# Two transformer blocks in one kernel: the last expert's result taken over after the overflow branch, bias rows read with a skewed pitch, and the w1·w3 product ahead of a remainder

### What is the reference?

```python
# first block, layer 1: experts, then the final norm
x = x + moe_swiglu(rms_norm(x, norm_ffn_g[1]), router_w, router_b, moe_w1, moe_w3, moe_w2)
x = rms_norm(x, final_norm_g)
# second block
x = x + 0.5 * swiglu_2(rmsnorm(x, ffn1_norm), ffn1_w1, ffn1_w3, ffn1_w2)
h = rmsnorm(x, mix_norm)
x = x + hybrid_mixer(h, ...)          # h @ w_in, then attention
x = x + 0.5 * swiglu_2(rmsnorm(x, ffn2_norm), ffn2_w1, ffn2_w3, ffn2_w2)

def swiglu_2(x, w1, w3, w2):
    return (jax.nn.silu(x @ w1) * (x @ w3)) @ w2

def dilated_group_attention(q, k, v, bias_tab, dilation, half):
    ...
    bias = bias_tab[t5_bucket(rel_steps * dilation)].transpose(2, 0, 1)
    scores = scores + bias.astype(jnp.float32)      # depends on key minus query alone
```

### What was edited?

The experts' last result isn't taken over ahead of the branch. Each engine now goes into the branch when it has finished its part of the last expert's weights; ScalarE's and VectorE's steps on the result (`results_high`, `results_low`), TensorE's product back to the tokens (`last_combine`) and VectorE's additions (`last_combined`) stand behind it. If the branch is taken, they are done in it first. The quarters of x are now released one by one to the squares of the final norm (`x_ready`), where one semaphore `moe_done` stood. `y_hi` lies at another address.

The three table products for the bias rows come between `hidden(1)` and `second(1)`, where they stood ahead of `hidden(1)`; ScalarE stores each row group 8 times. SyncE, ahead of the load of the unit `kd 0` and after the end of `second(1)`, reads them into `bias` with 16 transfers: transfer b fills partitions b, b+16, ..., the 8 partitions take one copy each, and the pitch from copy to copy is 16 elements short. So the reversed order comes from addresses, and the 24 products with the reversed identity and ScalarE's 24 copies are gone. ScalarE and VectorE now cut one half for the projections ahead of the mixer's norm and two behind its root or norm, where all three stood ahead.

In the experts' loop, VectorE's product of w1 and w3 stands ahead of the remainder of the half six ahead; it stood behind it.

```diff
@@ -233,17 +233,14 @@
         p.out("comb", j)
     p.out("nsum", N_FINAL1)
     p.out("nsum", N_FFN1B)
+
+    def ffn_b(f):
+        p.ffn(f, {w: f"ffn{f}_{w}_2" for w in ("w1", "w3", "w2")}, FF2)
+
+    ffn_b(1)
     for g in range(GROUPS):
         p.out("brow", g)
-
-    def ffn_b(f):
-        p.ffn(f, {w: f"ffn{f}_{w}_2" for w in ("w1", "w3", "w2")}, FF2)
-
-    ffn_b(1)
-    for h in range(GROUPS * HA):
-        if h == BIAS_NORM:
-            p.out("nsum", N_MIXB)
-        p.out("bias", h)
+    p.out("nsum", N_MIXB)
     for kind, n, at in (("qd", 6, 0), ("kd", 6, 6), ("vd", 6, 12)):
         for j in range(n):
             p.unit("w_in_2", at + j, kind, j)
...
@@ -468,7 +463,7 @@
         Pall_r = part_at(12288, 14592).rearrange("p (m s) -> p m s", m=TT)
         Pall = Pall_r.bitcast(F32)
         GT_r = part_at(14592, 16896)
-        y_hi, y_lo = part_at(28720, 29744), part_at(5120, 6144)
+        y_hi, y_lo = part_at(7168, 8192), part_at(5120, 6144)
         FFN = [split_memory(FF1, 21504, hid, mix_1), split_memory(FF2, 4096, hid2, mix_2),
                split_memory(FF2, 4096, hid2, mix_2)]
 
...
@@ -504,7 +499,7 @@
         O = [ctx.enter_context(nc.psum_tensor(f"O{n}", [P, 512], F32)) for n in range(NB)]
         S = ctx.enter_context(nc.psum_tensor("S", [P, 4, 512], F32))
         S2 = S[:, :, :].rearrange("p b c -> p (b c)")
-        brow_dram = nc.dram_tensor("bias_rows", [GROUPS * HA, 512], F32, kind="Internal").ap()
+        brow_dram = nc.dram_tensor("bias_rows", [P // SKEW, GROUPS * HA, 512], F32, kind="Internal").ap()
 
 
         loaded = [sem(f"slot{n}_loaded") for n in range(NS)]
...
@@ -650,7 +644,8 @@
             if n == N_MIX0:
                 eng.wait_ge(small_loaded, SMALL * 16)
             elif n == N_FINAL1:
-                eng.wait_ge(moe_done, 1)
+                o = main.last_comb(quarter)
+                eng.wait_ge(bank_free[o % NB], o // NB + 1)
             elif n == N_FFN1B:
                 eng.wait_ge(h_ready, 8 * N_FINAL1 + 2 * quarter + 2)
             elif n in MIXER_BEFORE:
...
@@ -678,6 +673,8 @@
             def bring(first, last):
                 for u in range(first, last):
                     array, index = plan.units[u]
+                    if u == plan.u["kd", 0]:
+                        skewed_bias()
                     if u >= NS and plan.released[u - NS] is None:
                         split_off(main, EXPERTS - 1, u - NS - plan.moe_u - (EXPERTS - 1) * MOE_UNITS)
                     elif u >= NS:
...
@@ -685,6 +682,15 @@
                         how, count = plan.released[u - NS]
                         sp.wait_ge(RELEASES[how], count)
                     sp.dma_start(ring[:, u % NS, :], a[array][index]).then_inc(loaded[u % NS], 16)
+
+            def skewed_bias():
+
+                sp.wait_ge(rows_stored, 16 * GROUPS)
+                sp.wait_ge(acc_units, FF1 + EXPERTS * FF1 + FF2)
+                for b in range(SKEW):
+                    rows_ = bass.AP(tensor=brow_dram.tensor, offset=P - 1 - b,
+                                    ap=[[GROUPS * HA * 512 - SKEW, P // SKEW], [512, GROUPS * HA], [1, 384]])
+                    sp.dma_start(bias[b:P:SKEW, :, :], rows_).then_inc(bias_loaded, 16)
 
             def expert_unit(x, e, i):
 
...
@@ -1256,58 +1262,43 @@
                     o = x.first_xg(j)
                     pe.wait_ge(x.bank_free[o % NB], o // NB + 1)
 
-            def last_combine(x):
-                pe.wait_ge(x.y_ready, 2 * (EXPERTS + x.before))
+            def last_combine(x, o, y_count):
                 for j in range(4):
-                    o = x.last_comb(j)
-                    pe.wait_ge(x.bank_free[o % NB], o // NB)
-                    product_of_slots(O[o % NB], j, slice(EXPERTS * T, (EXPERTS + 1) * T)).then_inc(x.bank_full, 1)
-
-            def combined(x):
-
-                for q in range(4):
-                    o = x.last_comb(q)
-                    pe.wait_ge(x.bank_free[o % NB], o // NB + 1)
+                    pe.wait_ge(x.y_ready, y_count - 1 + j // 2)
+                    if (o + j) // NB:
+                        pe.wait_ge(x.bank_free[(o + j) % NB], (o + j) // NB)
+                    product_of_slots(O[(o + j) % NB], j, slice(EXPERTS * T, (EXPERTS + 1) * T)).then_inc(x.bank_full, 1)
 
             first_gather(main, 1)
             seen[0] = plan.moe_o
             first_gathered(main)
             for e in range(EXPERTS):
                 expert(main, e)
-            last_combine(main)
-            seen[0] = plan.o["comb", 3] + 1
 
             pe.wait_ge(routed, 1)
             with pe.If(pe.value_load(flag[0:1, 0:1], min_val=0, max_val=1) != 0):
-                combined(main)
+                last_combine(again, 0, 2)
                 first_gather(again, 2)
-                gate_rows(again, 2, 2)
+                gate_rows(again, 6, 2)
                 gates_of_slots(again, 2)
                 pe.wait_ge(slot_gates_ready, 2)
                 first_gathered(again)
                 with pe.Fori(0, EXPERTS) as e:
                     expert(again, e)
-                last_combine(again)
-                combined(again)
+            last_combine(main, main.last_comb(0), 2 * EXPERTS)
+            seen[0] = plan.o["comb", 3] + 1
             norm_sum(N_FINAL1)
             norm_sum(N_FFN1B)
 
 
+            hidden(1)
             pe.wait_ge(table_loaded, 16)
             for g in range(GROUPS):
-                bank("brow", g)
-                pe.matmul(O[plan.o["brow", g] % NB][0:HA, :], btab[:, g * HA:(g + 1) * HA], onehot[:, g, :],
-                          start=True, stop=True).then_inc(bank_full, 1)
-            hidden(1)
+                b = bank("brow", g)
+                pe.matmul(b[0:HA, :], btab[:, g * HA:(g + 1) * HA], onehot[:, g, :], start=True, stop=True)\
+                  .then_inc(bank_full, 1)
             second(1)
-
-            for h in range(GROUPS * HA):
-                if h == BIAS_NORM:
-                    norm_sum(N_MIXB)
-                b = bank("bias", h)
-                if h % HA == 0:
-                    pe.wait_ge(rows_loaded[h // HA], 16)
-                pe.matmul(b[:, 0:384], flip, brevs[h // HA][:, h % HA, :], start=True, stop=True).then_inc(bank_full, 1)
+            norm_sum(N_MIXB)
             for kind in ("qd", "kd", "vd"):
                 for j in range(6):
                     from_parts((kind, j), dil, X_DIL if (kind, j) == ("qd", 0) else None)
...
@@ -1418,11 +1409,24 @@
                         if h < end:
                             split_high(h)
                     j = i // 2
+                    if f == 1 and i == 2 * x["ff"] + 1:
+                        bias_rows()
                     if i < 2 * x["ff"] and i % 2 == 0:
                         if j >= 4:
                             evacuated(act, "w3", f, j - 4)
                         b = filled(act, "w1", f, j)
                         act.activation(silu_tmp[:, j % 4, :], b[:, :], ACT.Silu).then_inc(freed("w1", f, j), 1)
+
+            def bias_rows():
+
+                for g in range(GROUPS):
+                    copy(brow[:, g, :], lambda b: b[0:HA, :], "brow", g)
+                for g in range(GROUPS):
+                    evacuated(act, "brow", g)
+                    copies = bass.AP(tensor=brow_dram.tensor, offset=g * HA * 512,
+                                     ap=[[512, HA], [GROUPS * HA * 512, P // SKEW], [1, 512]])
+                    act.dma_start(copies, brow[:, g, :].unsqueeze(1).broadcast_to((HA, P // SKEW, 512)))\
+                       .then_inc(rows_stored, 16)
 
             def exps(s):
 
...
@@ -1643,11 +1647,15 @@
                         turned_high(x, e, n - 1)
                     if name == "moe_w2" and n == FC - 3:
                         turned_high(x, e, FC - 1)
-                act.wait_ge(x.acc_units, e * FF1 + x.acc + FF1)
-                act.wait_ge(slot_gates_ready, 1 + x.before)
+                if not last:
+                    act.wait_ge(x.acc_units, e * FF1 + x.acc + FF1)
+                    results_high(x, e, 1 + x.before)
+
+            def results_high(x, e, gates):
+                act.wait_ge(slot_gates_ready, gates)
                 for half_ in range(2):
-                    act.activation(y_hi[:, half_ * 512:(half_ + 1) * 512], S[:, half_, :], ACT.Copy, scale=slot_gate[:, bass.ds(e, 1)])\
-                       .then_inc(x.y_hi, 1)
+                    act.activation(y_hi[:, half_ * 512:(half_ + 1) * 512], S[:, half_, :], ACT.Copy,
+                                   scale=slot_gate[:, bass.ds(e, 1)]).then_inc(x.y_hi, 1)
 
             def first_high(x):
                 for h in range(NWE):
...
@@ -1671,11 +1679,16 @@
 
             act.wait_ge(routed, 1)
             with act.If(act.value_load(flag[0:1, 0:1], min_val=0, max_val=1) != 0):
+                act.wait_ge(acc_units, main.acc + EXPERTS * FF1)
+                results_high(again, EXPERTS - 1, 1)
                 first_high(again)
                 first_gathered(again)
```

(91 more changed lines are left out.)

### What did one profiled run look like?

The page is one execution under the profiler, slowest core; times in us unless marked ns, Lnnn a source line. Parts: engine busy times, 40 slices in busy tenths (PEclk is TensorE's granted clock), DMA queues, the critical chain, the costliest instruction groups (busy, mean ns, idle before and its releaser), DMA issues.

```text
span 3032.8 us, 41398 instructions
## 1 busy us (share of the span) xinstructions
PE 2941.3 (97%) x17332; PEld 2620.7 (86%) x17332; DVE 1861.6 (61%) x2125; ACT 1525.1 (50%) x1844; POOL 86.8 (3%) x108
## 2 busy tenths in 40 slices
PE   7999999999999999999999999999979999999998
PEld 7888898999988898888888888888869989788898
DVE  5524345554553354889899999998945444642454
ACT  4234313434333333678777787777844353541343
POOL 1000100000100010000000000000000000000000
PEclk9999999999999998999999999999989999999999
DMA  6434344554434344899899998998955534123452
GB/s 236 140 123 150 133 148 159 186 184 167 153 125 139 112 166 151 309 343 374 331 355 348 343 375 337 355 357 335 359 195 187 189 125 158 66 84 135 159 189 88
DMA packets 92577, 649.38 MB, mean 214 GB/s; under 512 B 10147, under 2 KB 13475, under 8 KB 14304
## 3 DMA queue, kind: packets, MB, share of 16 engines
q1 hardware_dynamic: 87984, 639.21, 57.8%
q10 hardware_dynamic: 4400, 7.44, 0.7%
HBM read 645.52 MB, written 1.10 MB: 213 GB/s over the span
## 4 chain that ended last, share of the span: by engine, by line
PE 92%; DVE 3%; ACT 2%; POOL 1%; issue 1%; DMA 0%; ACTq 0%; DVEq 0%; SPq 0%
PE O L750 15%; PE O L796 9%; PE O L797 8%; PE O L798 8%; PE O L1194 7%; PE O L1195 7%; PE O L1196 7%; PE S L1221 3%; PE S L1218 3%; PE S L1224 3%; PE O L777 3%; PE S L797 2%; PE S L798 2%; PE S L796 2%; PE O L958 2%; POOL parts L1761 1%
## 5 line engine op out<-in xcount | busy, mean ns | idle before, releaser
L2146 DVE TENSOR_TENSOR parts<-ring,parts 128x1024 fp32r<-128x1024 f32 x672 | 811.6, 1223 | 90.4 <-ACT parts L1607 42.0
L1607 ACT ACTIVATE parts<-ring 128x1024 fp32r<-128x1024 f32 x672 | 711.0, 1061 | 223.5 <-PE O L1196 154.7
L1826 DVE TENSOR_TENSOR parts<-ring,parts 128x1024 fp32r<-128x1024 f32 x348 | 428.6, 1237 | 495.5 <-ACT parts L1380 495.3
L796 PE MATMUL O<-parts,parts 128*128 128x256 f32 x2208 | 636.1, 288 | 34.9 <-POOL parts L1761 30.9
L1380 ACT ACTIVATE parts<-ring 128x1024 fp32r<-128x1024 f32 x348 | 366.9, 1059 | 556.2 <-PE O L798 437.9
L797 PE MATMUL O<-parts,parts 128*128 128x256 f32 x2208 | 630.6, 286 | 0.0
L798 PE MATMUL O<-parts,parts 128*128 128x256 f32 x2208 | 630.3, 285 | 0.0
L750 PE MATMUL O<-arena,ring 128*128 128x256 f32 x2304 | 503.2, 379 | 0.0
L750 PEld LDWEIGHTS O<-arena,ring 128*128 128x128 f32 x2304 | 436.2, 190 | 62.4 <-issue 3.9
L796 PEld LDWEIGHTS O<-parts,parts 128*128 128x128 f32 x2208 | 426.4, 193 | 43.4 <-issue 24.0
L797 PEld LDWEIGHTS O<-parts,parts 128*128 128x128 f32 x2208 | 428.2, 194 | 0.2
(11 more groups left out here) (275 smaller groups left out, 3120.6 us busy)
## 6 DMA issues: line engine op xcount, KB each, us to landing
ring<-in_moe_w SPq DMA_DIRECT2D x336, 1024.0 KB, 5.0
ring<-in_ffn_w SPq DMA_DIRECT2D x108, 1024.0 KB, 4.8
ring<-in_w_in SPq DMA_DIRECT2D x96, 1024.0 KB, 4.8
ring<-in_w_kv SPq DMA_DIRECT2D x16, 1024.0 KB, 5.2
ring<-in_w_out SPq DMA_DIRECT2D x12, 1024.0 KB, 4.8
ring<-in_w_br_rg SPq DMA_DIRECT2D x8, 1024.0 KB, 4.8
ring<-in_w_br_xa SPq DMA_DIRECT2D x8, 1024.0 KB, 4.8
ring<-in_w_br_ml SPq DMA_DIRECT2D x8, 1024.0 KB, 4.9
```

The costliest lines, as they stand in the source:

```text
L796: pe.matmul(out, hi, x_hi, start=start, stop=False, skip_group_check=True)
L1607: act.activation(moe_w["w_hi"][h % NWE], ring[:, u % NS, (h % 2) * 1024:(h % 2 + 1) * 1024], ACT.Copy)\
L1826: dve.tensor_tensor(part(h, "w_lo"), half_of_unit(h), part(h, "w_hi"), ALU.subtract).then_inc(w_lo, 1)
L2146: dve.tensor_tensor(moe_w["w_lo"][h % NWE], ring[:, u % NS, (h % 2) * 1024:(h % 2 + 1) * 1024], moe_w["w_hi"][h % NWE], ALU.subtract).then ...
```

### How long did it take before?

| | |
|---|---|
| time, median of 3 runs | 3035.45 us (3034.49 to 3038.94) |
| the profiled execution | 3034.52 us, its span 3032.8 us |
| busy in the span | PE 97%, weight load 86%, VectorE 61%, ScalarE 50%, GpSimd 3% |
| mean granted TensorE clock | 0.982 of full speed |
| one expert to the next | 125.12 us; VectorE busy 114.3 us and ScalarE 97.3 us in 125 us; DMA share 0.93 |
| PE waiting in the experts (from 1300 us) | 11.6 us in 7 waits of 1.7 us at most, all for VectorE's w1·w3 product |
| 2213 to 2248 us, last expert to FFN | PE busy 15.74 of 35 us |
| 2437 to 2463 us, FFN to projections | PE busy 21.34 of 26 us, DMA share 0.12 |
| ScalarE's idle time before it takes the last expert's result | 7.04 us; VectorE's 6.50 us |
| results of the last expert: ScalarE, then VectorE | 1.26 us from 2212.56, 1.41 us from 2213.28 |
| three high parts, table load and a small operation, a square of a quarter (ScalarE) | 2.95 us, 1.28 + 0.20 us, 0.63 us |
| six passes of the table product (L1299), 512 columns each | 2.74 us |
| reading the shifted rows back, three transfers of 1536 KB | 3.13 us of issue, 10.1 us to landing |
| a norm's root, reciprocal | 0.47 us, 1.75 us |

### What was predicted before the run?

The prediction took TensorE to bound the experts and chains of small steps the two gaps around the first FFN. 4.1 + 6.0 - 1.4 + 14.2 = 22.9 us, with up to 1 us from the experts, gave 3012 us, range 3001 to 3021.

### Faster or slower?

The kernel needs nearly the same time, 0.47% less.

The changed kernel takes 3023.43 us (median of 5 runs, 3019.2 to 3025.69), the kernel before 3035.77 us (median of 5, 3034.49 to 3040.24): a ratio of 0.9953, 95% interval 0.9938 to 0.9967. That is 12.3 us less, about half of the 23.8 us that were forecast (3012 us beside 3035.77; the forecast's own sum was 22.9 us and up to 1 us more), and outside the range of 3001 to 3021 us. The profiled execution is the slowest of the five: 3025.69 us, its span 3023.9 us.

A forecast was written before the change was run, and what follows sets the result against it.

The forecast's parts named there:

- the 0 us booked for the bias transfers: Second gap: bias transfers, 10.1 us to landing before, meet a DMA share of 0.12; attention comes 100 us later; no cost.
- weights held up behind the 16 transfers: SyncE's queue: 1.5 KB pieces delay weights; with TensorE's branch lying bare over 25 us, about 3043 us; chance of slower 0.01.
- TensorE's branch: First gap: it now stands ahead of the last product; up to some 4 us fit beside ScalarE's and VectorE's steps.
- Removing the 24 bias products: Second gap, FFN to projections: without them the first projection starts near 2446 and not at 2460.24, 14.2 us less.
- taking the rows' store and read-back out of ScalarE's queue: Between second norm and FFN: high parts start near 2240.9 and not at 2246.87, 6.0 us less.
- The table products: Moved into the FFN, they cost 1.4 us there at the full clock, half of their 2.74 us.
- The result behind the branch: First gap: the final norm's first square starts at about 2218.3 and not at 2222.43, 4.1 us less.
- The product ahead of the remainder: Experts: the 1.66 us wait ends early but the next product still needs the bank; 0 to 1 us in all.

### Why the forecast of 23.8 us came out at 12.3 us

**Main cause.** The bias is read from DRAM by 16 transfers of 8 partitions each, placed in SyncE's queue ahead of the weight unit `kd 0`. They kept that queue for 32.0 us at about 100 GB/s; the load of `kd 0` was issued at 2457.25 and landed 26.3 us later, where such a load otherwise takes 4.8 us, since the bias was still being moved until 2480.3. TensorE stood still for 11.8 us (14.4 us with the slow clock behind it). With the number of copies doubled, so that 8 transfers of 16 partitions carry the same pieces from the same place in the queue, the rate was 196 GB/s, the stall was gone and the kernel took 3009.3 us, a ratio of 0.9910 (0.9889 to 0.9930) where the change has 0.9953 (0.9938 to 0.9967). Three transfers over all 128 partitions, same bytes and pieces but the bias mirrored, ran at 363 GB/s and gave 3008.97 us. So neither the bytes nor the pieces of 1.5 KB held up the weights, but how few partitions each transfer covers. Without the stall the gain is some 27 us (a ratio of 0.9910) and so above the forecast: the forecast's other terms were also off, in both directions, as told below.

**The step that failed.** The step was the 0 us booked for the bias transfers. The forecast took 10.1 us to landing for a transfer of the kernel before, found a DMA share of 0.12 and attention 100 us away. But the 10.1 us belonged to transfers over 128 partitions; over 8 partitions the transfers cost 14.4 us. And the time that counted was not attention's but that of `kd 0`, the next load behind the transfers in the same queue, which is needed some 40 us after the first projection starts. The forecast named this very way, weights held up behind the 16 transfers, as its strongest one to a slower kernel, but without its price (together with TensorE's branch it gave over 25 us for it, and 3012 + 25 is 3037, not the 3043 us that stand there).

**Two factors in the transfers.** The share of busy DMA engines was 0.56 with 8 partitions in a transfer and 1.10 with 16, and the rate 100 and 196 GB/s. The Trainium skill, "DMA: Bandwidth & Descriptors", section "Why a DMA increments its semaphore by 16 and not by 1", says that a transfer is split over the largest number of engines, up to 16, that divides the outermost size of both its sides; by that rule 8 partitions give 8 engines and 16 give 16, and the two shares agree. The other factor is the time of a piece: 65 ns in wide transfers, 138 ns where a transfer took every 16th partition, 139 ns with every 8th, 253 ns with 8 adjacent ones, which made the kernel 3058.49 us. The Trainium skill, "SBUF — State Buffer", section "Door 1: The DMA port swizzle (why `[64,N]` ≈ `[32,N]`)", maps groups of four adjacent partitions to ports; by it the 8 adjacent partitions share 2 ports, four engines on each, every 16th partition reaches 4 ports and every 8th reaches 8, two engines on each, and all 128 reach 16, one engine on each. The measured 1 : 2.1 : 3.9 agrees with one, two and four engines on a port. The ports themselves show in no run here. Between 8 and 16 partitions both the busy engines and, by this mapping, the ports doubled, so these two kernels don't tell the two apart. Eight engines with pieces of 65 ns would move some 190 GB/s (an estimate, 8 × 1536 bytes in 65 ns), about what 16 partitions gave; so by this estimate the slow pieces matter as much as the idle engines.

**Removing the 24 bias products: right in kind, 4 us too much.** Forecast 14.2 us between the FFN and the projections. The first projection did start 14.0 us sooner against the FFN's end, but its result came only 10.3 us sooner. The same in small ahead of the FFN: taking the rows' store and read-back out of ScalarE's queue was to give 6.0 us and gave 4.2. The forecast shifted the start and kept the pace behind it. The pace changed, since the high and low parts now run beside VectorE's norm: GpSimd's subtractions took 0.82 us each ahead of the FFN and 1.07 us ahead of the projections, VectorE's eight outputs 5.6 us. With the high parts held back until the norm was complete, they took 0.69 us each and 3.26 us ahead of the FFN (0.90 us each and 3.25 us ahead of the projections, where GpSimd still met two of VectorE's remainders). Of the 3.7 us missing at the projections 2.9 us lie in the first 24 products, which follow GpSimd (8.40 us, before 5.54 us). The other 0.8 us lie behind them, where the clock was low: it stood at 1.2 GHz for 10.2 us in this stretch, before for 3.4 us. Ahead of the FFN the two were 0.9 and 0.6 us.

**The table products: 1.4 us forecast, 2.74 us measured.** They were priced at half of their 2.74 us because they were taken to have run at the slow clock before. They had not: the window around them in the kernel before (the third number from the end is the clock) had a granted clock of 1.00.

```profile
2238.00:2243.00 5.00, 2.83 (x7) 0.44 (x6) 4.20 (x8) 2.23 (x4) 0.00 (x0) 1.00 0.07 8
```

In the FFN each of the six passes takes the same 589 ns, and the FFN's stretch grew by 3.1 us.

**The result behind the branch: right, and 2 us better.** The first square was forecast at 2218.3 and so 4.1 us sooner. It came 5.5 us behind the start of the last result's high part (2206.73 to 2212.26), where before it came 9.9 us behind (2212.56 to 2222.43): 4.3 us. The norm's first sum also ran in 3.69 us where it had taken 5.55 us, since the clock had fallen in the longer standstill before. TensorE's branch cost nothing that shows.

**The product ahead of the remainder: the move of the wait was right, its worth was not.** The forecast saw that TensorE would wait for the bank instead, and booked 0 to 1 us. The waits did become 0.28 and 0.99 us, and the clean distance between experts fell by 0.2 us only, 125.11 to 124.90 us. But after the undivided wait of 1.66 us the granted clock fell from 2.4 GHz to 1.2 GHz in three of seven experts (0.57 of full speed as the mean from 2104 to 2108 us). Two of these falls lie between experts and made the distance 1.6 us longer each; in no distance of the traces with the new order did that show. From the first expert's product to the last result the change took 990.9 us and the kernel before 997.2 us. With this order alone, everything else as before, the kernel took 3027.48 us beside 3038.69 us, ratio 0.9970 (0.9961 to 0.9980). So this smallest edit is worth 6 to 12 us of the median, of which the traces show 6.4 us in the experts; the rest is not located. What the other parts brought was largely eaten by the stall at `kd 0`. How often the clock falls in the kernel before is known from one trace only, so that the order keeps it from falling rests on 3 of 7 waits there and none of 42 in six traces; that it explains that kernel's wide spread (3028 to 3040 us) is argued, not shown.

### What carries over to other kernels?

Price a transfer from one with the same number and spread of partitions, not from one with the same bytes; and ask of every transfer put into a queue which load stands next behind it and when that one is needed. When a chain is shortened so that its stages overlap, take the pace of each stage from a place where they already overlap (at the norm ahead of the kernel's last FFN the trace before had GpSimd at 0.82 us each and VectorE's eight outputs at 5.63 us). A wait that is only cut in two can still pay, if it keeps the clock up.

### What did the runs show of the hardware?

- Transfers with pieces of 1.5 KB moved 363 GB/s over 128 partitions, 196 GB/s over 16 (every 8th), 100 GB/s over 8 (every 16th) and 55 GB/s over 8 adjacent ones.
- The issue of such transfers is held back by their rate: 16 of them kept the queue for 32.0 us at 100 GB/s and for 55.8 us at 55 GB/s, three wide ones with the same bytes for 1.9 us.
- VectorE's eight norm outputs (two inputs in SBUF) took 3.26 us alone and 5.64 us beside GpSimd's subtractions, which went from 0.69 to 0.82 us each. The Trainium skill, "SBUF — State Buffer", section "SBUF: two separate sides", says that such a VectorE instruction and a GpSimd instruction that reads SBUF take one pair of ports in turns. Both were indeed slower side by side, but not by the whole of it: a step of the two took 0.87 us, where one after the other would be 0.41 + 0.69 = 1.10 us.
- One idle stretch of 1.66 us was followed in three of seven experts by 3.4 us at 1.2 GHz (one trace); two of 0.28 and 0.99 us with work between them were not, in any of the seven experts of six traces.
